# Reordering and double-buffering the memory cross-attention and output-projection loops of a hybrid encoder layer

### What does this kernel compute?

```python
def mem_attend(q, k, v):
    s = jnp.einsum('bqhd,bmhd->bhqm', q, k).astype(jnp.float32) * (MEM_DIM ** -0.5)
    p = jax.nn.softmax(s, axis=-1)
    return jnp.einsum('bhqm,bmhd->bqhd', p.astype(v.dtype), v)
...
    merged = (gates[:, :, 0] * (a_out @ w_br_a) + gates[:, :, 1] * (b_out @ w_br_b)
              + gates[:, :, 2] * (m_out @ w_br_m))
    x = x + rms_norm(merged @ w_out, norm_mix_post)

    up = rms_norm(x, norm_ffn_pre) @ w_up
    up, ffn_conv_new = causal_dwconv(up, ffn_conv_prev, ffn_conv_w, ffn_conv_b)
    ua, ub = jnp.split(up, 2, axis=-1)
    hid = jax.nn.gelu(ua, approximate=True) * ub
    x = x + rms_norm(hid @ w_down, norm_ffn_post)
```

### Which lines change?

The memory loop is split into a query part `mm_A` and the rest `mm_B`, and `mm_A` of iteration i+1 is recorded ahead of `mm_B` of iteration i, with two copies of the scratch tiles. The output loop is split likewise into `ob_A` (load of x, matmuls, evictions) and `ob_B` (norms, residual, store), with two copies of its tiles; the second copies lie where `aT`, `bT` and `mT` were. In the feed-forward, the copies of the two carried columns move from GpSimd to the default engine of the helper, VectorE.

```diff
-        for gi, (t0, n) in enumerate(GROUPS):
+        qhs = [ar.bf(128, 512), ar.bf(128, 512)]
+        ptms = [ar.bf(128, 2, 512), ar.bf(128, 2, 512)]
+        rlms = [ar.f32(128, 512), ar.f32(128, 512)]
+        mits = [(gi, h) for gi in range(len(GROUPS)) for h in range(4)]
+
+        def mm_A(i):
+            gi, h = mits[i]
+            t0, n = GROUPS[gi]
+            ps = nb()
+            for c in range(8):
+                P.mm(ps[:, 0:n], wq[:, c, h * 128:(h + 1) * 128], xnT[:, c, t0:t0 + n], start=(c == 0), stop=(c == 7))
+            P.act(qhs[i % 2][:, 0:n], ps[:, 0:n], AF.Identity, bias=bcol(3600 + 128 * h))
+
+        def mm_B(i):
...
+            qh, ptm, rlm = qhs[i % 2], ptms[i % 2], rlms[i % 2]
...
+        mm_A(0)
+        for i in range(len(mits)):
+            if i + 1 < len(mits):
+                mm_A(i + 1)
+            mm_B(i)
...
-        oT = ar.f32(128, 8, 512)
-        xs = ar.f32(128, 8, 512)
-        rb = ar.f32(128, 512)
-        for gi, (t0, n) in enumerate(GROUPS):
+        oTs = [ar.f32(128, 8, 512), ar.f32_at(aT_off, 128, 8, 512)]
+        xss = [ar.f32(128, 8, 512), ar.f32_at(bT_off, 128, 8, 512)]
+        rbs = [ar.f32(128, 512), ar.f32(128, 512)]
+        sqs = [ar.bf(128, 8, 512), ar.bf_at(mT_off, 128, 8, 512)]
...
+        def ob_A(gi):
+            t0, n = GROUPS[gi]
+            oT, xs = oTs[gi % 2], xss[gi % 2]
             P.dma("sp", xs[:, :, 0:n], xT3[:, :, t0:t0 + n])
             for oc in range(8):
                 ps = nb()
                 for c in range(8):
                     P.mm(ps[:, 0:n], wo[:, c, oc * 128:(oc + 1) * 128], mergedT[:, c, t0:t0 + n], start=(c == 0), stop=(c == 7))
                 P.act(oT[:, oc, 0:n], ps[:, 0:n], AF.Copy)
-            rms_bcast(oT[:, :, 0:n], 8, n, 1024.0, rb[:, 0:n])
+
+        def ob_B(gi):
...
+            rms_bcast(oT[:, :, 0:n], 8, n, 1024.0, rb[:, 0:n], sq=sq[:, :, 0:n])
             for oc in range(8):
                 P.stt(oT[:, oc, 0:n], oT[:, oc, 0:n], g_post[:, oc:oc + 1], rb[:, 0:n], ALU.mult, ALU.mult)
                 P.tt(xs[:, oc, 0:n], xs[:, oc, 0:n], oT[:, oc, 0:n], ALU.add)
-            P.dma("sp", x1scr.rearrange("(c p) n -> p c n", p=128)[:, :, t0:t0 + n], xs[:, :, 0:n])
-            rms_bcast(xs[:, :, 0:n], 8, n, 1024.0, rb[:, 0:n])
+            P.dma("sp", x1s3w[:, :, t0:t0 + n], xs[:, :, 0:n])
+            rms_bcast(xs[:, :, 0:n], 8, n, 1024.0, rb[:, 0:n], sq=sq[:, :, 0:n])
             for c in range(8):
                 P.stt(xnT[:, c, t0:t0 + n], xs[:, c, 0:n], g_fpre[:, c:c + 1], rb[:, 0:n], ALU.mult, ALU.mult)
+
+        ob_A(0)
+        for gi in range(len(GROUPS)):
+            if gi + 1 < len(GROUPS):
+                ob_A(gi + 1)
+            ob_B(gi)
...
                 if gi < 3:
-                    P.copy(apre_n[:, 0:2], apre[:, n:n + 2], eng="pool")
-                    P.copy(bpre_n[:, 0:2], bpre[:, n:n + 2], eng="pool")
+                    P.copy(apre_n[:, 0:2], apre[:, n:n + 2])
+                    P.copy(bpre_n[:, 0:2], bpre[:, n:n + 2])
```

More of the change, by code:

```diff
@@ L361, in _view, with f32_at @@
         return v
+    def f32_at(self, off, *shape):
+        n = int(np.prod(shape[1:]))
+        return self._view(self.A[:, off:off + n], shape)
     def bf_at(self, off, *shape):
@@ L467, in build @@
         m_after_xn = ar.mark()
+        aT_off = ar.mark()
         aT = ar.bf(128, 4, NT)
@@ L779, in build @@
         ar.release(s1)
+        bT_off = ar.mark()
         bT = ar.bf(128, 4, NT)
@@ L937, in build @@
         dbg("bT", bT[:, 0, :])
+        mT_off = ar.mark()
         mT = ar.bf(128, 4, NT)
@@ L971, in build @@
         P.dma("pool", mv[:, 1], I["cmv"].rearrange("(t p) f -> p t f", p=128))
-        qh = ar.bf(128, 512)
-        ptm = ar.bf(128, 2, 512)
-        rlm = ar.f32(128, 512)
-        for gi, (t0, n) in enumerate(GROUPS):
-            seq = 0 if gi < 4 else 1
[L977 to L994, removed]
@@ new lines, in mm_B @@
+        def mm_B(i):
+            gi, h = mits[i]
+            t0, n = GROUPS[gi]
+            seq = 0 if gi < 4 else 1
+            qh, ptm, rlm = qhs[i % 2], ptms[i % 2], rlms[i % 2]
+            for mt in range(2):
+                sps = nb()
+                P.mm(sps[:, 0:n], mkT[:, seq, h, mt * 128:(mt + 1) * 128], qh[:, 0:n])
+                P.act(ptm[:, mt, 0:n], sps[:, 0:n], AF.Exp, scale=QSC)
+            ops_ = nb()
+            lps = nb()
+            for mt in range(2):
+                P.mm(ops_[:, 0:n], mv[:, seq, mt, h * 128:(h + 1) * 128], ptm[:, mt, 0:n], start=(mt == 0), stop=(mt == 1))
+            for mt in range(2):
+                P.mm(lps[:, 0:n], ones_b, ptm[:, mt, 0:n], start=(mt == 0), stop=(mt == 1))
+            P.act(rlm[:, 0:n], lps[:, 0:n], AF.Ln)
+            P.act(rlm[:, 0:n], rlm[:, 0:n], AF.Exp, scale=-1.0)
+            P.tt(mT[:, h, t0:t0 + n], ops_[:, 0:n], rlm[:, 0:n], ALU.mult)
@@ L1038, in build @@
         P.dma("pool", wo, wv("w_out"))
-        oT = ar.f32(128, 8, 512)
-        xs = ar.f32(128, 8, 512)
-        rb = ar.f32(128, 512)
-        for gi, (t0, n) in enumerate(GROUPS):
+        oTs = [ar.f32(128, 8, 512), ar.f32_at(aT_off, 128, 8, 512)]
+        xss = [ar.f32(128, 8, 512), ar.f32_at(bT_off, 128, 8, 512)]
+        rbs = [ar.f32(128, 512), ar.f32(128, 512)]
+        sqs = [ar.bf(128, 8, 512), ar.bf_at(mT_off, 128, 8, 512)]
+        x1s3w = x1scr.rearrange("(c p) n -> p c n", p=128)
+        def ob_A(gi):
+            t0, n = GROUPS[gi]
+            oT, xs = oTs[gi % 2], xss[gi % 2]
             P.dma("sp", xs[:, :, 0:n], xT3[:, :, t0:t0 + n])
@@ L1048, in build @@
                 P.act(oT[:, oc, 0:n], ps[:, 0:n], AF.Copy)
-            rms_bcast(oT[:, :, 0:n], 8, n, 1024.0, rb[:, 0:n])
+        def ob_B(gi):
+            t0, n = GROUPS[gi]
+            oT, xs, rb, sq = oTs[gi % 2], xss[gi % 2], rbs[gi % 2], sqs[gi % 2]
+            rms_bcast(oT[:, :, 0:n], 8, n, 1024.0, rb[:, 0:n], sq=sq[:, :, 0:n])
             for oc in range(8):
```

### What does the profiler show before the change?

How to read it: one execution, slowest core, us unless ns; L and a number is a source line. 1 busy time by engine, 2 the same in 40 slices (tenths; PEclk the granted TensorE clock), 3 DMA queues, 4 the chain that set the end, 5 groups by cost and what they waited for, 6 DMA issues and landing times.

```text
span 2357.1 us, 30820 instructions; the slowest of 8 cores (2331.5 to 2357.1 us)
## 1 busy us (share of the span) xinstructions
PE 1545.5 (66%) x8041; PEld 709.9 (30%) x8041; DVE 1035.6 (44%) x1736; ACT 1034.8 (44%) x1714; POOL 171.2 (7%) x277
## 2 busy tenths in 40 slices
PE   1438578884545553531779999644488878866895
PEld 0113233334222222221224444211133333322342
DVE  2464420010354656452114444233488888870222
ACT  3227568783334343431442222133376766651211
POOL 0000000002000000000001110000022222210000
PEclk8769868785766676755879999866699999988997
DMA  5141200139400000016304442212333333345222
GB/s 149 7 67 75 77 19 20 24 34 131 66 1 0 1 0 1 1 5 85 72 5 44 41 41 21 36 72 107 90 29 28 28 33 33 28 49 104 72 100 88
DMA packets 199484, 110.98 MB, mean 47 GB/s; under 512 B 156476, under 2 KB 168508, under 8 KB 198784
## 3 DMA queue, kind: packets, MB, share of 16 engines
q0 software_dynamic: 133328, 48.41, 20.8%
q1 hardware_dynamic: 65984, 60.60, 9.7%
HBM read 125.01 MB, written 27.71 MB: 65 GB/s over the span
## 4 chain that ended last, share of the span: by engine, by line
PE 53%; DMA 15%; DVE 13%; ACT 11%; issue 7%; DVEq 0%; SPq 0%; ACTq 0%; POOLq 0%; POOL 0%
PE PS L138 53%; ACT A L158 10%; DVE A L161 5%; DVE A L171 5%; DMA A<-w_up 4%; DMA A<-w_in 2%; DMA A<-cv 2%; DMA ml_n<-A 1%; DMA A<-w_down 1%; DVE A L166 1%; DMA A<-xT 1%; ACT L158 1%; DMA A<-w_mem_kv 1%; DMA A<-w_out 1%; DVE A L177 0%
## 5 line engine op out<-in xcount | busy, mean ns | idle before, releaser
L138 PE MATMUL PS<-A 128*128 128x512 bf16 (+7 forms) x7956 | 1541.6, 357 | 766.1 <-ACT A L158 310.6
L138 PEld LDWEIGHTS PS<-A 128*128 128x128 bf16 (+2 forms) x7956 | 702.3, 107 | 1595.7 <-issue 1060.2
L171 DVE SCALAR_TENSOR_TENSOR A<-A 128x512 f32<-128x512 f32 (+4 forms) x895 | 559.6, 656 | 507.7 <-ACT A L158 438.3
L158 ACT ACTIVATE A<-PS 128x512 f32<-128x512 f32 (+10 forms) x701 | 387.7, 580 | 498.3 <-PE PS L138 471.8
L158 ACT ACTIVATE A<-PS,A 128x512 f32<-128x512 f32 (+4 forms) x593 | 357.1, 613 | 506.5 <-PE PS L138 485.5
L158 ACT ACTIVATE A<-A 128x512 f32<-128x512 f32 (+8 forms) x372 | 277.2, 747 | 206.7 <-DVE A L161 133.7
L161 DVE TENSOR_TENSOR A<-PS,A 128x512 f32<-128x512 f32 (+6 forms) x111 | 70.8, 637 | 475.4 <-ACT A L158 382.4
L161 DVE TENSOR_TENSOR A<-A 128x512 f32<-128x512 f32 (+6 forms) x304 | 202.8, 667 | 86.0 <-ACT A L158 39.4
L161 DVE TENSOR_TENSOR A<-A,PS 128x512 f32<-128x512 f32 (+2 forms) x171 | 95.5, 569 | 135.2 <-PE PS L138 126.8
L174 POOL COPY A<-A 128x2 f32<-128x2 f32 (+2 forms) x148 | 60.8, 411 | 628.9 <-ACT A L158 372.6
L158 ACT ACT_TABLE_LOAD x48 | 61.6, 1283 | 96.7 <-DVE A L161 36.4
(11 more groups left out here) (19 smaller groups left out, 43.7 us busy)
## 6 DMA issues: line engine op xcount, KB each, us to landing
A<-xT SPq DMA_DIRECT2D x8, 2048.0 KB
A<-w_up POOLq DMA_DIRECT2D x44, 256.0 KB, 5.1
x1scr<-A SPq DMA_DIRECT2D x4, 2048.0 KB
A<-x1scr SPq DMA_DIRECT2D x4, 2048.0 KB
yT<-A SPq DMA_DIRECT2D x4, 2048.0 KB
A<-w_in POOLq DMA_DIRECT2D x2, 3072.0 KB, 25.9
A<-w_in POOLq DMA_DIRECT2D x24, 256.0 KB, 5.5
A<-w_down POOLq DMA_DIRECT2D x2, 2816.0 KB, 31.5
```

The source lines that it names most:

```text
L138: return self.add("pe", lambda e: e.matmul(out, lhsT, rhs, start=start, stop=stop), rd, [out])
L158: return self.add("act", lambda e: e.activation(out, in_, func, **kw), rd, wr)
L171: return self.add(eng, lambda e: e.scalar_tensor_tensor(out, in0, scalar, in1, op0, op1), rd, [out])
```

### How fast was the old version?

| | us |
|---|---|
| time before, median of 2 runs | 2428.06 |
| lowest and highest run | 2372.39 and 2483.74 |
| the profiled execution's own time | 2358.59 |
| its span, slowest core | 2357.1 |
| spans of the eight cores | 2331.5 to 2357.1 |

### What happened to the run time?

Change in run time: -2.1%.

| | before | after |
|---|---|---|
| median, us | 2372.69 (10 runs) | 2322.51 (11 runs) |
| lowest and highest, us | 2361.39 to 2483.74 | 2316.79 to 2333.05 |
| profiled execution, us | 2358.59 | 2319.93 |
| its slowest core's span, us | 2357.1 | 2318.4 |

The ratio is 0.979 with a 95% interval of 0.976 to 0.982: some 50 us less, on the edge of 2%. In some executions of any of these kernels the cores of one half of the chip show a lower clock and the time is longer, as it was in one of the two runs behind the 2428 us that stood ahead of the prediction; the ratios, and the medians given for the experiments, leave such executions out.

The account below looks back on a forecast made before the run. It took the kernel to be bound by chains of dependent work across engines in both reordered loops and by VectorE in the feed-forward's first half; -6, -8 and -6 us sum to -20, giving 2345 us, range 2305 to 2388.

Parts of the forecast that it names:

- its three terms: Memory attention -6 us, output stage -8 us and feed-forward -6 us, together -20 us.
- a feed-forward that might give 35 us: Feed-forward's first half: if VectorE's stalls vanish with TensorE's, it gives 35 us and the kernel takes 2315 us.
- a feed-forward that grows by 30 us: Feed-forward: added copies and waits cost VectorE 0.3 us each in 22 chunks, sfconv still stalls it; kernel 2385 us.
- The memory loop, forecast at 6 us: Memory attention: TensorE still waits for an eviction and two exponentials, only the score matmuls hide; -6 us.
- 0.4 us for each full iteration: Memory attention: the hidden score matmuls save 0.4 us in each of 16 full iterations.
- The output loop, forecast at 8 us: Output stage: steady period hardly moves; 7 and some 5 us go at the end, x loads may return 4; -8 us.
- The main argument: Output stage: projection and norms still alternate in TensorE's and ScalarE's order, so the steady period of about 43 us hardly moves.
- The 7 us for the last group's x load: Output stage's end: the last group's wait for its x load and its projection go, 7 us.
- The 5 us for the first w_up load: After the output stage: some 5 us of the first w_up load go.
- The feed-forward, forecast at 6 us: Feed-forward's first half: w_up wait vanishes, but VectorE is nearly full and gets more copies; -6 us.
- TensorE's 62.6 us of waits for w_up: Feed-forward's first half: these waits vanish when the copies move, but little of the 62.6 us is on the path.
- The six small copies a chunk: Feed-forward's first half: six more small copies on VectorE, about 0.6 us in a chunk of 17.5 us.

### Why was the prediction right in its time and wrong in the size of its three terms?

The kernel became 2.1% faster for two reasons. The reordered memory loop alone gave 1.3% (2339 against 2364 us): TensorE waits once instead of twice in an iteration, and its clock stays up. Moving the carried copies to VectorE alone gave 0.8% (2345 against 2364 us): the load of the next stage's weights starts earlier. The output loop alone gave nothing (2366 against 2364 us, ratio 0.999 [0.996, 1.003]). The forecast was 2345 us in a range of 2305 to 2388; 2322.5 was measured. Its direction held; the gain was 50 us, and 20 were forecast. That the time lies in the range is in part luck: the range reached so far down for a feed-forward that might give 35 us, and what filled it was a memory loop that gave 25. One sum of the forecast does not come out: a feed-forward that grows by 30 us instead of giving 6 makes 2381 us, where 2385 was stated.

**The memory loop, forecast at 6 us, gave 25 us in the two traces.** The forecast counted 0.4 us for each full iteration, the score matmuls alone, because TensorE would still wait for an eviction and two exponentials. The trace showed one wait of 0.98 us in an iteration where there had been two, 0.93 us behind the eviction and 0.62 us behind the first exponential: the score matmuls run while ScalarE evicts the next query part, so that TensorE waits only for the rest of that eviction and one exponential. An iteration fell from 5.17 to 4.44 us, 0.73 us, or 12 us over 16. The forecast left out the clock altogether. In the kernel before, the granted clock of the profiled core was 1.00 from 1142 to 1183 us. From there it was 0.51 in most of the long run of matmuls of an iteration (2.4 GHz is 1.00, 1.2 GHz is 0.50) and 0.98 in the part with the two waits, and an iteration took 6.85 us, although no engine had more to do. With five useless matmuls added to each old iteration, so that TensorE had almost no waits left, the clock stayed at 1.00 in all cores from 1145 to 1210 us, the loop went from 100.3 to 90.3 us, and the kernel from 2364 to 2349 us. So about 10 of the 25 us are the clock and 15 the order. The Trainium skill, in "TensorE: Matmul & The Clock Gate", section "A second HAM failure mode: psum-queue depth-cycling", tells of matmul groups between which "the PE micro-idles" often enough that the clock swings between its two levels; the trace agrees: two waits under 1 us in every iteration, and a clock of 0.51 and 0.98 in turn.

**The output loop, forecast at 8 us, gave nothing that can be measured.** The main argument held: every engine keeps its list in order, both norm matmuls of a group stand between two projections on TensorE, and eight evictions stand ahead of the square on ScalarE, so a group took about 43 us before and after, and the loop 190.6 and 189.3 us. What failed are the sums at its end. The 7 us for the last group's x load were mostly other work: VectorE waited only 1.9 us for that load. The 5 us for the first w_up load were a misreading: the load at 1720 us in the chain was the second chunk's; the first had been issued at 1693.5 us, and TensorE began the feed-forward behind the norm's matmuls at 1705 us without waiting for weights.

**The feed-forward, forecast at 6 us, gave about 20.** The forecast held that TensorE's 62.6 us of waits for w_up were hardly on the path, since VectorE sets the length. The waits vanished and the first half took 407 us as before, but not for that reason. With the copies left on GpSimd and the weights simply recorded a chunk ahead, the same half took 376 instead of 407 us, so the waits for weights, with VectorE's waits for sfconv that went with them, had lengthened the half by 31 us. The six small copies a chunk were put at 0.6 us; a pair costs 0.46 us, three pairs 1.4 us, 30 us over 22 chunks. So the copies took back on VectorE what freeing the weights gave, and two errors of the forecast cancelled. The step that was missing: TensorE, no longer starved, runs ahead until it waits for ScalarE (62.0 us in the half) and ScalarE for VectorE. TensorE was done with `xnT` 25 us before VectorE's end, not 6. `w_down` is loaded into the place of `xnT`, so its load now runs while VectorE drains. With w_down's loads held back until VectorE was through, and all else kept, the gain was gone (2372 against 2375 us, ratio 0.999 [0.995, 1.002]).

### What carries over to other kernels?

Recording one group's front ahead of the last group's back overlapped nothing in the output loop (190.6 and 189.3 us), where in-order lists still put the back's matmuls between two fronts; it paid in the memory loop, where it took one of two waits away. Look at which instruction stands next in each list, not at how many buffers there are. An engine that is not the bottleneck and loses its waits can still pay at the next stage boundary, when its lead frees a buffer earlier and a load starts sooner. Before small operations are moved to the bottleneck engine, see whether the order of a DMA list is the real trouble: loading ahead made that half 31 us shorter, moving the copies left it as it was.

### What did the runs show of the hardware?

In the later part of the old memory loop the clock was 0.51 in most of an iteration's long run of matmuls, although TensorE's two waits in an iteration were only 0.93 and 0.62 us, and an iteration took 6.85 us there instead of 5.17. Useless matmuls in those waits kept it at 1.00, so that more work took less time: 90.3 us instead of 100.3 for the loop. With one wait of 0.98 us in an iteration of 4.44 us it stayed at 1.00 too, from 1142 to 1200 us in the kernel after.

A copy of two elements in each of 128 partitions takes 171 ns on VectorE, nearly a quarter of the 752 ns of a scalar-tensor-tensor operation on 512, and a pair of copies lengthened the five operations of a group by 0.46 us. The Trainium skill says in "VectorE: DVE Perf Modes", in the section on the TRN2 errata, that operations with a source in SBUF run slower than specified by a fixed cost per instruction, not by a constant factor; the 171 ns for two elements agree in kind.

Landing times of the same load varied between kernels, each read on one core of one execution. With no load of x beside it w_out took 14.2 us with the copies alone on VectorE and 17.3 us before; with one beside it, 18.2 us with the output loop alone and 23.0 us after. Why they differ within each pair is left open.
